# Finer waits in a gated two-branch mixer, and one subtraction issued a lookup earlier

## The edit

In the first two units after each of the two norms, the last three chunks are done for one unit and then for the other. The Y units wait for BL chunk by chunk and for each PSUM set by itself. The high and low parts of a merged chunk are made inside the merge loop, right after its merge, and the w_o units wait for each set by itself. In the search, the subtraction for the next tile's first block stands ahead of the second fold instead of ahead of the third.

```diff
--- before.py
+++ after.py
@@ -371,16 +371,19 @@
 
         def pair_products(pe, first, base):
 
-            for k in range(KD):
-                pe.wait_ge(xl_done, base + k + 1)
-                for s in (first, 1 - first):
-                    for n in range(3):
-                        for t in range(3):
-                            w, x = ((WH, XH), (WH, XL), (WL, XH))[n]
-                            mm = pe.matmul(PS[:, 3 * s + t, 0:TH], w[:, s, k * P:k * P + P],
-                                           x[:, k, t * TH:t * TH + TH], start=(k == 0 and n == 0), stop=(k == KD - 1 and n == 2))
-                    if k == KD - 1:
-                        mm.then_inc(unit_done, 1)
+            both = KD - 3
+            order = [(k, s) for k in range(both) for s in (first, 1 - first)]
+            order += [(k, s) for s in (first, 1 - first) for k in range(both, KD)]
+            for k, s in order:
+                if s == first:
+                    pe.wait_ge(xl_done, base + k + 1)
+                for n in range(3):
+                    for t in range(3):
+                        w, x = ((WH, XH), (WH, XL), (WL, XH))[n]
+                        mm = pe.matmul(PS[:, 3 * s + t, 0:TH], w[:, s, k * P:k * P + P],
+                                       x[:, k, t * TH:t * TH + TH], start=(k == 0 and n == 0), stop=(k == KD - 1 and n == 2))
+                if k == KD - 1:
+                    mm.then_inc(unit_done, 1)
 
         rms_sems = {n: {k: sem(f"{n}_{k}") for k in ("sq", "sum", "mm", "ln", "rn")} for n in ("na", "nb", "nc")}
 
@@ -988,11 +991,8 @@
                     row = HID[:, ds(2 * i + q, 1), :].rearrange("p n t -> p (n t)")
                     act.activation(row, row, ACT.Sigmoid).then_inc(sig_done, 1)
                     act.activation(sig[:, q, :], sig[:, q, :], ACT.Sigmoid).then_inc(sig_done, 1)
-
-            act.wait_ge(m_done, KD)
-            act.wait_ge(unit_done, filled(unit_of(B_O - 1)))
-            for k in range(KD):
-                act.activation(XH[:, k, :], HID[:, k, :], ACT.Copy).then_inc(mh_done, 1)
+                    act.wait_ge(m_done, 2 * i + (q + 1))
+                    act.activation(XH[:, ds(2 * i + q, 1), :].rearrange("p n t -> p (n t)"), row, ACT.Copy).then_inc(mh_done, 1)
 
             with act.Fori(0, KD // 2) as i:
                 for r in range(2):
@@ -1383,19 +1383,24 @@
                     products(pe, 1 - r, 1 - r, XH, XL).then_inc(unit_done, 1)
 
             pe.wait_ge(ol_done, H)
-            pe.wait_ge(bl_done, H)
+            pe.wait_ge(free_c, B_Y - B_Z + 1)
             with pe.Fori(0, KD // 2) as i:
                 for q in range(2):
                     pe.wait_ge(lo_done, 2 * i + (B_Y + q + 1))
                     pe.wait_ge(y_read, 4 * i + (2 * q + 1))
-                    products(pe, (1 + q) % 2, 1, BH, BL, range(0, H)).then_inc(unit_done, 1)
+                    products(pe, (1 + q) % 2, 1, BH, BL, range(0, H), ready=(bl_done, 0) if q == 0 else None).then_inc(unit_done, 1)
+                    if q == 0:
+                        pe.wait_ge(free_c, B_Y - B_Z + 2)
                     pe.wait_ge(y_read, 4 * i + (2 * q + 2))
                     products(pe, (1 + q) % 2, 0, OH, OL, range(H, KD), H).then_inc(unit_done, 1)
 
+            pe.wait_ge(y_read, 2 * KD + 1)
             with pe.Fori(0, KD // 2) as i:
                 for r in range(2):
                     pe.wait_ge(lo_done, 2 * i + (B_O + r + 1))
                     pe.wait_ge(free_h, 2 * i + (r + 1))
+                    if r == 1:
+                        pe.wait_ge(y_read, 2 * KD + 2)
                     products(pe, 1 - r, 1 - r, XH, XL, ready=(ml_done, 0) if r == 0 else None).then_inc(unit_done, 1)
             pe.wait_ge(free_h, KD + 2)
             rms_pe(pe, rms_sems["nb"], rn)
@@ -1787,6 +1792,8 @@
                     g_lows(NPAIR, f"d{s}")
             dve.wait_ge(l2_ln, 2 * H + 1 + H)
             dve.drain().then_inc(free_c, 2)
+            dve.drain().then_inc(y_read, 2)
+            dve.drain().then_inc(free_h, 2)
             g_lows(NPAIR, "s")
             for h in range(H):
                 row = QKV[:, h, :]
@@ -1848,7 +1855,6 @@
                 dve.wait_ge(bh_done, i + 1)
                 dve.tensor_tensor(BL[:, i, :], bc[:, :], BH[:, i, :].bitcast(F32), ALU.subtract).then_inc(bl_done, 1)
 
-            dve.drain().then_inc(y_read, 2)
             with dve.Fori(0, KD // 2) as i:
                 for q in range(2):
                     row = thirds(HID[:, ds(2 * i + q, 1), :].rearrange("p n t -> p (n t)"))
@@ -1861,10 +1867,10 @@
                     dve.tensor_tensor(thirds(sig[:, q, :]), pset(0), thirds(sig[:, q, :]), ALU.mult).then_inc(y_read, 1)
                     dve.drain()
                     dve.tensor_tensor(row, row, thirds(sig[:, q, :]), ALU.add).then_inc(m_done, 1)
-            dve.drain().then_inc(free_h, 2)
-            for k in range(KD):
-                dve.wait_ge(mh_done, k + 1)
-                dve.tensor_tensor(XL[:, k, :], HID[:, k, :], XH[:, k, :].bitcast(F32), ALU.subtract).then_inc(ml_done, 1)
+                    dve.wait_ge(mh_done, 2 * i + (q + 1))
+                    dve.tensor_tensor(thirds(XL[:, ds(2 * i + q, 1), :].rearrange("p n t -> p (n t)")), row,
+                                      thirds(XH[:, ds(2 * i + q, 1), :].rearrange("p n t -> p (n t)")).bitcast(F32),
+                                      ALU.subtract).then_inc(ml_done, 1)
 
             rms_zero(dve, rms_sems["nb"], rn)
             with dve.Fori(0, KD // 2) as i:
@@ -1988,6 +1994,7 @@
                 dve.tensor_tensor(by_head(pick), by_head(hot), values(delta), ALU.mult)
                 fold(e1)
                 dve.tensor_tensor(pick[:, :, :, :], hot[:, :, :, :], names(dstart), ALU.mult)
+                e_low(FIRST_E[i + 1])
                 fold(firstf)
                 dve.drain()
                 dve.tensor_tensor(topf[:, :], topf[:, :], firstf[:, :], ALU.subtract)
@@ -1995,7 +2002,6 @@
                 dve.tensor_tensor(hot[:, :, :, :], places(topf), names(iota_b), ALU.is_equal)
                 dve.drain()
                 dve.tensor_tensor(by_head(pick), by_head(hot), values(second), ALU.mult)
-                e_low(FIRST_E[i + 1])
                 fold(e2)
                 dve.wait_ge(sel_e, n)
                 dve.tensor_reduce(r(gsum), g3, AX.X, ALU.add)
```

## The program it belongs to

```python
xn = rmsnorm(x, g_norm_mix)
b_c, c_c, h_c, qkv, z, a_raw, b_raw, gates = jnp.split(xn @ w_in, offs, axis=-1)
conv_out, _ = causal_conv(c_c * h_c, buf_a, w_conv_a)
y_a = (b_c * conv_out) @ w_out_a
...
o, s_new = gated_delta_chunked(q, k, v, g, beta, s0)
y_b = (norm(o) * silu(z)) @ w_out_dn
gate_a, gate_b = jnp.split(jax.nn.sigmoid(gates), 2, axis=-1)
h = x + (gate_a * y_a + gate_b * y_b) @ w_o
# peer: per token and head, top 16 of 128 x 128 product keys, then 16 experts
q = rmsnorm(h) @ w_query
top_s, top_i = top_k(q . sub_keys, 16); best_s, best_j = top_k(all sums of pairs, 16)
out = sum_k softmax(best_s)[k] * gelu(xb . expert_u[eid[k]]) * expert_v[eid[k]]
```

## The kernel as it stood

| what | value |
| --- | --- |
| median of 3 runs (range) | 3488.58 us (3487.09 to 3494.86) |
| span of the profiled execution | 3500.7 us |
| TensorE matmul busy | 3350.9 us (96%) |
| VectorE busy | 2591.7 us (74%) |
| ScalarE busy | 1018.7 us (29%) |
| GpSimd busy | 977.2 us (28%) |
| chain that ended last | PE 77%, DVE 17%, DMA 2% |

### Profiler output for the unedited kernel

One profiled execution on the slowest core, in us unless ns is written; L12 is line 12 of the kernel. 1 busy time (PEld: TensorE's weight loads), 2 busy tenths in 40 slices (PEclk: granted clock), 3 DMA queues, 4 the chain that ended last, 5 costly groups with the idle time before them and its releaser, 6 DMA issues.

```text
span 3500.7 us, 56614 instructions
## 1 busy us (share of the span) xinstructions
PE 3350.9 (96%) x21384; PEld 3291.5 (94%) x21384; DVE 2591.7 (74%) x4995; ACT 1018.7 (29%) x1349; POOL 977.2 (28%) x773
## 2 busy tenths in 40 slices
PE   6999999999998999998998899999999999999996
PEld 6999999899998999998997899999999999999996
DVE  5554444233343379999997899999999999999996
ACT  5742222321322232222543122222222222222222
POOL 0000000000000111111002555555555555555550
PEclk8999999999999999999999999999999999999998
DMA  2111011111322232334889999899998999999992
GB/s 105 40 45 36 29 36 64 68 48 42 141 85 73 89 107 102 106 112 136 266 266 307 333 337 328 318 327 326 338 329 317 327 327 340 328 321 321 329 326 104
DMA packets 304353, 698.46 MB, mean 200 GB/s; under 512 B 23873, under 2 KB 124225, under 8 KB 303201
## 3 DMA queue, kind: packets, MB, share of 16 engines
q0 software_dynamic: 98592, 362.97, 28.5%
q1 hardware_dynamic: 104112, 276.89, 23.3%
q10 hardware_dynamic: 101520, 56.89, 5.3%
HBM read 604.44 MB, written 92.22 MB: 199 GB/s over the span
## 4 chain that ended last, share of the span: by engine, by line
PE 77%; DVE 17%; DMA 2%; DVEq 2%; ACT 1%; issue 1%; ACTq 0%; SPq 0%; PEldq 0%
PE PS L1532 29%; PE PS L365 16%; PE PS L1515 14%; PE PS L1223 6%; PE PS L1253 5%; DVE HOTG L2052 3%; PE PS L1447 3%; PE PS L380 1%; DVE HOT L2048 1%; DVE HOT L2049 1%; DVE fold L1980 1%; DVE besti L1924 1%; DVE sc L1915 1%; DVE besti L1916 1%; DVEq L1978 1%
## 5 line engine op out<-in xcount | busy, mean ns | idle before, releaser
L1532 PE MATMUL PS<-AH,VH 128*128 128x368 f32 x2048 | 513.8, 332 | 20.4 <-DVE VL L2075 10.9
L1532 PE MATMUL PS<-AH,VL 128*128 128x368 f32 x2048 | 515.2, 332 | 0.0
L1532 PE MATMUL PS<-AL,VH 128*128 128x368 f32 x2048 | 509.7, 330 | 0.0
L746 POOL DMA_INDIRECT SLOT<-rows_u,EID x256 | 346.4, 1353 | 578.5 <-DVE XLF L2091 257.5
L746 POOL DMA_INDIRECT SLOT<-rows_v,EID x256 | 333.7, 1304 | 205.7 <-DVE SLOT L2082 167.5
L1532 PEld LDWEIGHTS PS<-AH,VH 128*128 128x128 f32 x2048 | 365.2, 189 | 22.7 <-DVE VL L2075 12.1
L1532 PEld LDWEIGHTS PS<-AL,VH 128*128 128x128 f32 x2048 | 366.2, 189 | 0.0
L1532 PEld LDWEIGHTS PS<-AH,VL 128*128 128x128 f32 x2048 | 365.8, 189 | 0.0
L2091 DVE SCALAR_TENSOR_TENSOR XLF<-SLOT,GA,XLF 128x1024 f32<-128x1024 f32 x256 | 328.0, 1281 | 0.5 <-DMA SLOT<-rows_v,EID 0.2
L1109 ACT ACTIVATE VH<-VRAW 128x512 fp32r<-128x512 f32 x256 | 157.8, 628 | 567.7 <-PE PS L1532 567.7
L2082 DVE SCALAR_TENSOR_TENSOR SLOT<-SLOT,XHF 128x1024 f32<-128x1024 f32 x256 | 312.6, 1221 | 3.3 <-DMA SLOT<-rows_u,EID 3.3
(11 more groups left out here) (331 smaller groups left out, 6478.3 us busy)
## 6 DMA issues: line engine op xcount, KB each, us to landing
RAW<-experts_u SPq DMA_DIRECT2D x128, 512.0 KB, 6.4
VRAW<-experts_v SPq DMA_DIRECT2D x256, 256.0 KB, 5.8
gate_matrices<-stg ACTq DMA_DIRECT2D x21, 2048.0 KB, 10.2
GW<-gate_matrices SPq DMA_DIRECT2D x96, 384.0 KB, 7.2
RAW<-weights SPq DMA_DIRECT2D x69, 512.0 KB, 3.6
activations<-AS SPq DMA_DIRECT2D x64, 368.0 KB, 2.4
AS<-activations SPq DMA_DIRECT2D x64, 368.0 KB, 3.0
GW<-gate_matrices SPq DMA_DIRECT2D x32, 320.0 KB, 6.0
```

What stands on the lines that cost most here:

```text
L746: pool.indirect_dma_start(out=SLOT[n % NSLOT][:, :], out_offset=None, in_=table, in_offset=bass.IndirectOffsetOnAxis(ap=ids, axis=0)).then ...
L1532: mm = pe.matmul(PS[:, 4 + 2 * (d % 2) + t, 0:CH], w[:, d % 2, c * P:c * P + P], x[:, c, t * CH:t * CH + CH], start=(c == 0 and n == 0), s ...
```

## Expected

TensorE was taken to pace the mixer, VectorE's lookups the search; gains of 3 to 4.5, about 7.5, 3 and 2 us, with none from the search, made about 16 us: 3473 us, range 3466 to 3481.

## Measured

The kernel needs nearly the same time, 0.44% less.

Measured beside each other on one chip, the changed kernel took 3476.71 us (median of 6 runs, 3474.53 to 3485.79) and the kernel before 3494.95 us (median of 6, 3487.09 to 3495.95). The ratio is 0.9956, 95% interval 0.9946 to 0.9966: 15 us faster by the ratio (0.44% of 3494.95 us), 12 to 19 us by its interval; the two medians are 18 us apart.

The account below looks back on a forecast made before the run.

Parts of the forecast that it names:

- Start of the Y units: Mixer: TensorE's 4.3 us wait for a low part goes, a gap of about 2 us opens; net 3 to 4.5 us.
- Start of the w_o units: Mixer: the 5.3 us wait for the first merged low part and slow matmuls costing some 2 us go; gain about 7.5 us.
- First pair: First two weight units: first ends some 4.4 us earlier, most of the 4.2 us eviction wait goes; gain 3 us.
- Query pair: First two units after the second norm: TensorE's 2 us idle after the weights' low part goes; gain 2 us.
- The search: Moved subtraction: VectorE's lookups carry the stage, so no gain, perhaps a loss of 1 to 2 us in one tile.
- the forecast's way to a slower kernel: Search, other eight tiles: high part unready earlier, VectorE stalls up to 5 us each, 3510 us; chance of slower 0.02.

## Afterwards

### Why the prediction was right, and where its terms were off

The forecast was 3473 us, about 16 us less than before, all from four starts of stages in which TensorE, which sets the pace of the mixer, stood waiting; the search was to give nothing. Measured were 3476.71 us and a gain of 15 us by the ratio of 0.9956. (The 3473 us were counted from 3488.58 us, the kernel before in its first three runs; beside the changed kernel it took 3494.95 us, so the gains are what to compare.) The main cause is the one named: TensorE no longer waits at these starts. With the change complete except for the search's subtraction the kernel took 3475.13 us beside 3497.37 us (ratio 0.9935); with the search's subtraction alone it took 3494.82 us beside 3494.96 us (ratio 1.0004). How large the gain is, the runs say less exactly: the two measurements of the whole change give 15 and 17 us, the whole without the search's move 23 us, and the three parts of it that gain, each alone, 10.5, 6 and 8.7 us.

**Start of the Y units (the two output projections): 3 to 4.5 us forecast.** With these waits alone the kernel ran 6 us faster (ratio 0.9983), and in the trace 4.6 us were gained up to the start of the w_o units, just above the range. The gap that was forecast behind it, since the first merge has to wait for the gates' sigmoid, came as 2.1 us. The 4.3 us and the half-rate matmuls behind them were saved, and 2.1 us of that were given back. A smaller piece had not been foreseen: the new gap can cost clock too (below).

**Start of the w_o units: 7.5 us forecast.** With the split of the merged chunks inside the loop alone it was 8.7 us (ratio 0.9975), in the trace about 7.5 us: 5.3 us of waiting and the slow groups after it. The added passes on ScalarE and VectorE cost nothing that shows, since no wait of TensorE's appeared inside the loop.

**First pair (the first two weight units of the kernel): 3 us forecast; this term was sized too small.** The wait fell from 4.2 to 1.3 us, as forecast, but the working behind it was off. It had the first unit end 4.4 us earlier, for three chunks. In the old order the first unit already ended one chunk ahead of the second, so only two chunks are gained: its eviction moved from 0.3 us after the start of the pair's last group of matmuls to 2.7 us before it, 2.9 us. And the sum counted no slow matmuls behind the wait, though it did so for the w_o units. In the trace before, the seven groups of three matmuls after that wait start 0.81 to 1.02 us apart, 2.8 us more in all than at full rate (59.25 to 65.48 us, less seven times 0.485); in the trace after, they start 0.5 us apart. Other traces with the old order have six or only three such groups there. The stretch up to the first row norm is 4.1 to 5.8 us shorter with the new order alone than in the four traces with the old order: the 2.9 us of waiting, and the slow groups.

**Query pair (the first two units after the second norm): 2 us forecast.** The 2.1 us wait is gone in every trace with the new order, which gave 2.3 us. Together the two pairs gave 10.5 us alone (ratio 0.9970, interval 0.9958 to 0.9982) where 5 were forecast, so even the interval's near end, 6 us, is above it. The traces give the pairs 6 to 8 us; the rest of the 10.5 is not theirs by any trace.

**The search: no gain, a loss of 1 to 2 us in one tile.** The kind was right: VectorE's lookups carry the stage, TensorE's waits for the subtraction fell from 13.6 to 9.0 us and bought nothing. (That VectorE hardly waits was loosely read: in the trace before it waits 30.3 us for the first scores and 13.9 us for high parts, in a stage of some 435 us.) The loss in the first tile is 3.1 us (62.5 us in place of 59.4), as VectorE reaches the subtraction 2.96 us ahead of ScalarE's high part; this term was too small by 1 to 2 us. The second tile gives about 1 us back. The other tiles don't repeat the loss, which was the forecast's way to a slower kernel.

**The total.** That it came out so close is in part luck: the first pair gave about 2 us more than its term, and the search lost about 2 us that the sum of 16 us did not hold. Added up over the stretches that the change touches (up to the first row norm, from the last low part of the conv result to the first score matmul, the first tile), the whole's two traces are 17.0 and 15.9 us shorter than the one of before. Of this about 1 us is again luck: behind the long wait of the second norm, which the change leaves alone, four and five groups of matmuls ran slowly in place of seven. The second trace gains less mainly because of the clock. After a gap of 2.1 us ahead of the second Y unit, one of the two traces went on at full rate; after one of 2.4 us the other went on at half rate, with a granted clock of 0.51 from 887.8 to 891.2 us:

```profile
887.21 0.75 PE L365 MATMUL PS<-BH,WH 128*128 128x352 f32 x3 [2.38 <-DVE HID L1864]
887.80 1.02 PE L365 MATMUL PS<-BL,WH 128*128 128x352 f32 x3
...
888.62 1.08 PE L365 MATMUL PS<-BH,WL 128*128 128x352 f32 x3
889.50 1.08 PE L365 MATMUL PS<-BH,WH 128*128 128x352 f32 x3
890.38 1.05 PE L365 MATMUL PS<-BL,WH 128*128 128x352 f32 x3
891.26 0.66 PE L365 MATMUL PS<-BH,WL 128*128 128x352 f32 x3
```

From the last low part of the conv result to the first score matmul that trace needs 302.7 us, the other 300.9. The Trainium skill, "TensorE: Matmul & The Clock Gate", Part 1, says that the number of slow matmuls differs between runs of one kernel; these two traces of one kernel agree: four groups start over 0.8 us apart behind this gap in one and none in the other, and the stretches differ by 1.8 us.

What stays open: why the whole and the whole without the search's move are 8 us apart in their medians, 3483.21 and 3475.13 us. In the two profiles all but about 1 us of the difference lies in the DeltaNet stage (the gated delta branch), hundreds of microseconds ahead of the search, and there two executions of the same kernel differ by 7.5 us as well (595.8 and 588.3 us). From the first score matmul to the end the search's move costs 1.5 to 2 us in these traces. The twelve executions of the whole change point the same way: six took 3474.5 to 3477.1 us at a mean granted clock of 0.984 to 0.987, five took 3485.2 to 3486.5 us at 0.981 to 0.983, and one 3481.2 us. All five without the move took 3472.3 to 3476.8 us. That points to chance in the clock, but with so few runs it isn't shown.

### What to carry to other kernels

When an engine that sets the pace waits at the start of a stage, look at which chunk and which buffer its first instruction really needs, and wait for these alone; the saving was here the wait plus the slow matmuls behind it, less the new wait for the input that comes next (the gates). Work that engines with slack do for the next stage can go inside the loop that produces its input; here that was worth about 7.5 us. Moving an operation up in the list of the engine that sets the pace gained nothing here, and lost the 3 us for which its own input wasn't ready.

### What the runs showed of the hardware

TensorE's half rate, 1.2 in place of 2.4 GHz, followed waits of 4.2 to 7.4 us in the traces looked at here (granted clock 0.50 from 59.3 to 65.4 us in the trace before, behind a wait of 4.25 us), and made groups of three matmuls start 0.88 us apart in place of 0.48. How many groups it lasted differed: seven, six, six and three behind the same first wait in four traces. Not expected was that a wait of only 2.1 to 2.4 us could bring it too. In the 10 us that begin near the end of the gap ahead of the second Y unit the granted clock was 1.00 in two traces (gap 2.1 us in both) and 0.83 in two (2.2 and 2.4 us). The 2.1 us wait behind the query pair was followed by full rate in three traces of the old order and by four groups at half rate in the fourth, so the length of the wait alone doesn't decide it.

The DeltaNet stage, in which TensorE does many small matmuls with short waits between them, took 586.5 to 595.8 us in eight traces, although the change alters no work in it (one and the same kernel took 588.3 and 595.8 us); its clock over 50 us was between 0.86 and 1.00, and its length grew with the number of windows at 0.86. This spread of 9 us is over half of what the whole change gains, and only marks of the same work in each trace keep the two apart.
